# Expert scatter on four row tiles, fed from an output kept in four blocks of 32 partitions

### What is the reference?

```python
def moe_swiglu(h, router_w, router_b, w_gate, w_up, w_down):
    tokens = h.reshape(-1, dm)                     # 256 x 1024
    logits = tokens @ router_w + router_b
    top_logit, top_idx = lax.top_k(logits, TOP_K)  # 2 of 8
    gates = jax.nn.softmax(top_logit, axis=-1)
    ...
    xs = tokens[slot_tok].reshape(n_blocks, MOE_BLOCK, dm)

    def expert_block(args):
        xb, e = args
        return (jax.nn.silu(xb @ w_gate[e]) * (xb @ w_up[e])) @ w_down[e]

    ys = lax.map(expert_block, (xs, block_exp)).reshape(cap, dm)
    ys = ys * slot_gate[:, None].astype(ys.dtype)
    out = jax.ops.segment_sum(ys, slot_tok, num_segments=n_tok)
    return out.reshape(bsz, seq, dm)
```

### What does the change do?

`ys` keeps the layout in which the down product leaves it: 128 partitions, block j of 32 partitions holding the output columns 256j to 256j+255, three groups wide. One ScalarE copy of 128x768 writes it in place of twelve. The scatter becomes 24 products of 32 rows by 128 columns against 32x256, in row tile j, three (g) added up in PSUM for each output piece, so that one scatter is 48 records. GT has to stand in each of the four blocks, so `Gg` repeats the 32 slots of a group four times, six transposes of 128x128 stand where two of 96x128 stood, and the copy to GT is 128x768 in place of 96x256. The scatter of an expert stands in one piece behind the first part of gate and up, and VectorE does the products of that part ahead of the adds. The output leaves in four stores of 256 KB in place of two of 512 KB.

```diff
--- before.py
+++ after.py
@@ -265,10 +265,11 @@
         av = v3(take(512), 2)
         avT = take(512).rearrange("p (b f s) -> p b f s", b=2, f=2)
         xgT = v3(take(KT * CAP), KT)
-        ys = take(1024)
+
+        ys = v3(take(3 * 256), 3)
         G = v3(take(TT * CAP), TT)
-        Gg = v3(take(TT * CAP), TT)
-        GT = v3(take(256), TT)
+        Gg = take(TT * 3 * P).rearrange("p (a g j s) -> p a g j s", a=TT, g=3, j=4)
+        GT = take(TT * 3 * P).rearrange("p (a g t) -> p a g t", a=TT, g=3)
         rt = take(1024)
         sil3 = v3(take(3 * FC), 3)
         av3 = v3(take(3 * FC), 3)
@@ -425,7 +426,7 @@
         prod_ready = flag("prod_ready", 9)
         turn_full = flag("turn_full", 6)
         turned = flag("turned", 6)
-        ys_ready = flag("ys_ready", 2)
+        ys_ready = flag("ys_ready", 1)
         router_s = flag("router_s", 2)
         router_d = flag("router_d", 2)
         router_a = flag("router_a", 1)
@@ -610,7 +611,9 @@
                     do(tt_op(pw[:, 0, 0:n], pw[:, 0, 0:n], pw[:, 0, 0:n], ALU.mult))
                     do(tt_op(pw[:, 0, 0:n], pw[:, 0, 0:n], pw[:, 2, 0:n], ALU.subtract))
 
-        LAST_BANKS = (0, 1, 2, 7)
+        def scatter_place(j, tt, last):
+
+            return (4 * tt + j, 0) if last else (4 + j, 256 * tt)
 
         block = ctx.enter_context(nc.Block())
 
@@ -711,10 +714,11 @@
                 experts(1 + NE, 1)
                 experts(1 + 2 * NE, 2)
                 sp.wait_ge(x_added.sem, 3 * (4 * NE + 4))
-            for tt in range(TT):
-                sp.wait_ge(x_added.sem, 4 * NE + 2 * tt + 2)
-                sp.dma_start(out[tt * P:(tt + 1) * P, :], x[:, tt, :]).then_inc(out_sem, 16)
-            sp.wait_ge(out_sem, 16 * TT)
+            for i in range(4):
+                tt, at = i // 2, 512 * (i % 2)
+                sp.wait_ge(x_added.sem, 4 * NE + i + 1)
+                sp.dma_start(out[tt * P:(tt + 1) * P, at:at + 512], x[:, tt, at:at + 512]).then_inc(out_sem, 16)
+            sp.wait_ge(out_sem, 16 * 4)
 
 
         @block.tensor
@@ -1084,16 +1088,19 @@
                 mm(ps[:, 5, 0:8], ones[:], sel[:, 0:8], start=True, stop=False)
                 mm(ps[:, 5, 0:8], ones[:], sel[:, 8:16], start=False, stop=True).then_inc(router_s.sem, 1)
 
-            def scatter(ve, qs, banks=(7, 3, 7, 3)):
-
-                for q in qs:
-                    if q == 0:
-                        pe.wait_ge(ys_ready.sem, 2 * ve + 2)
-                        pe.wait_ge(gt_ready.sem, ve + 1)
-                    if banks[q] in banks[:q]:
-                        pe.wait_ge(x_added.sem, 4 * ve + q - 1)
-                    mm(ps[:, banks[q], :], GT[0:CAP, q // 2, :], ys[0:CAP, (q % 2) * 512:(q % 2) * 512 + 512],
-                       start=True, stop=True).then_inc(sc_full.sem, 1)
+            def scatter(ve, last=False):
+
+                pe.wait_ge(ys_ready.sem, ve + 1)
+                pe.wait_ge(gt_ready.sem, ve + 1)
+                for tt in range(TT):
+                    for g in range(3):
+                        for j in range(4):
+                            rows = slice(GROUP * j, GROUP * j + GROUP)
+                            b, at = scatter_place(j, tt, last)
+                            ins = mm(ps[:, b, at:at + 256], GT[rows, tt, g, :], ys[rows, g, :],
+                                     start=(g == 0), stop=(g == 2))
+                            if g == 2 and (j % 2 if last else tt):
+                                ins.then_inc(sc_full.sem, 1)
 
             def gather(v):
 
@@ -1179,16 +1186,15 @@
                 def expert(e, last):
                     v, ve = e - 1, e - 1 + ps_no
                     pe.wait_ge(xg_ready.sem, 2 * v + 2)
-                    gate_up(v, 0, (0, 1))
-                    scatter(ve, (0, 1))
-                    gate_up(v, 0, (2,))
-                    scatter(ve, (2, 3))
-                    gate_up(v, 0, (3,))
+                    gate_up(v, 0, range(GUQ))
+                    scatter(ve)
 
                     gate_up(v, 1, (0, 1))
                     pe.wait_ge(x_added.sem, 4 * ve + 4)
                     for tt in range(TT):
-                        ins = pe.transpose(ps[0:CAP, 6, tt * P:(tt + 1) * P], Gg[:, tt, :], ident[:])
+                        for g in range(3):
+                            four = Gg[:, tt, g].rearrange("p j s -> p (j s)")
+                            ins = pe.transpose(ps[:, 5 + tt, g * P:(g + 1) * P], four, ident[:])
                     ins.then_inc(gt_full.sem, 1)
                     turn(v, 0)
                     gate_up(v, 1, (2, 3))
@@ -1217,7 +1223,7 @@
                         expert(e, False)
                 expert(first + NE - 1, True)
 
-                scatter(first + NE - 1 + ps_no, range(4), LAST_BANKS)
+                scatter(first + NE - 1 + ps_no, True)
 
 
             pe.wait_ge(ident_ready.sem, 1)
@@ -1519,13 +1525,8 @@
                         turned_copy(v, 1)
                         gates(v, 2)
                         turned_copy(v, 2)
-                        for j in range(4):
-                            steps_done(act, v, ("d", D_UNITS - 1), (j,))
-                            for g in range(3):
-                                ins = act.copy(ys[GROUP * g:GROUP * g + GROUP, 256 * j:256 * j + 256],
-                                               ps[GROUP * j:GROUP * j + GROUP, 4 + g, 0:256])
-                            if j % 2:
-                                ins.then_inc(ys_ready.sem, 1)
+                        steps_done(act, v, ("d", D_UNITS - 1))
+                        act.copy(ys, ps[:, 4:7, 0:256]).then_inc(ys_ready.sem, 1)
 
                     if ps_no == 0:
                         for e in range(first, first + NE):
@@ -2179,18 +2180,23 @@
                 do(ts(ovf[:], rmx[:, 0:1], float(CAP), None, ALU.is_gt), router_d)
 
             def choose(col, f):
-
+                four = bc(v3(iota[:, 0:CAP], 3), [P, 3, 4, GROUP], 2)
                 for a in range(2):
                     ts(G[:, a, :], iota[:, 0:CAP], rpos[:, a, bass.ds(col, 1)], rsel[:, a, bass.ds(col, 1)],
                        ALU.is_equal, ALU.mult)
-                    ins = ts(Gg[:, a, :], iota[:, 0:CAP], rpos[:, a, bass.ds(col, 1)], rgate[:, a, bass.ds(col, 1)],
+                    ins = ts(Gg[:, a], four, rpos[:, a, bass.ds(col, 1)], rgate[:, a, bass.ds(col, 1)],
                              ALU.is_equal, ALU.mult)
                 ins.then_inc(f.sem, 1)
 
-            def add_pieces(ve, qs, banks=(7, 3, 7, 3)):
-                for q in qs:
-                    dve.wait_ge(sc_full.sem, 4 * ve + q + 1)
-                    tt_op(residual(q), residual(q), ps[:, banks[q], :], ALU.add).then_inc(x_added.sem, 1)
+            def add_pieces(ve, last=False):
+
+                for i in range(4):
+                    dve.wait_ge(sc_full.sem, 4 * ve + i + 1)
+                    if last:
+                        to, piece = v3(residual(i), 2), ps[:, 2 * i:2 * i + 2, 0:256]
+                    else:
+                        to, piece = x[:, :, 256 * i:256 * i + 256], v3(ps[:, 4 + i, :], 2)
+                    tt_op(to, to, piece, ALU.add).then_inc(x_added.sem, 1)
 
             def products(v, q):
                 for r in range(3):
@@ -2200,9 +2206,8 @@
 
             def experts(first, ps_no):
                 choose(0, g_ready)
-                dve.memset(GT[0:CAP], 0.0).then_inc(gt_ready.sem, 1)
-                for hf in range(2):
-                    dve.memset(ys[0:CAP, hf * 512:(hf + 1) * 512], 0.0).then_inc(ys_ready.sem, 1)
+                dve.memset(GT, 0.0).then_inc(gt_ready.sem, 1)
+                dve.memset(ys, 0.0).then_inc(ys_ready.sem, 1)
                 if ps_no == 0:
                     count_overflow()
 
@@ -2212,10 +2217,10 @@
                         dve.wait_ge(gat_full.sem, 2 * v + r + 1)
                         tt_op(xgT[:, 4 * r:4 * r + 4, :], v3(ps[:, r, 0:4 * CAP], 4),
                               bc(pp(1, "ln_ffn", 4 * r, 4), [P, 4, CAP], 2), ALU.mult).then_inc(xg_ready.sem, 1)
-                    add_pieces(ve, range(4))
                     products(v, 0)
+                    add_pieces(ve)
                     dve.wait_ge(gt_full.sem, e)
-                    dve.tensor_copy(GT[0:CAP], v3(ps[0:CAP, 6, 0:2 * P], 2)).then_inc(gt_ready.sem, 1)
+                    dve.tensor_copy(GT, ps[:, 5:7, 0:3 * P].rearrange("p a (g t) -> p a g t", g=3)).then_inc(gt_ready.sem, 1)
                     choose(e - first + 1, g_ready)
                     products(v, 1)
                     products(v, 2)
@@ -2226,7 +2231,7 @@
                 else:
                     with dve.Fori(first, first + NE) as e:
                         expert(e)
-                add_pieces(first + NE - 1 + ps_no, range(4), LAST_BANKS)
+                add_pieces(first + NE - 1 + ps_no, True)
 
             experts(1, 0)
             over = dve.value_load(ovf[0:1, 0:1])
```

### What did one profiled run look like?

One profiled execution on the slowest core, in us unless ns is written; L12 is line 12 of the kernel. 1 busy time (PEld: TensorE's weight loads), 2 busy tenths in 40 slices (PEclk: granted clock), 3 DMA queues, 4 the chain that ended last, 5 costly groups with the idle time before them and its releaser, 6 DMA issues.

```text
span 1537.4 us, 28102 instructions
## 1 busy us (share of the span) xinstructions
PE 1447.5 (94%) x12138; PEld 786.4 (51%) x12138; DVE 442.9 (29%) x886; ACT 212.6 (14%) x478; POOL 212.7 (14%) x418
## 2 busy tenths in 40 slices
PE   7779879999999898989899999999999999999997
PEld 6657765444444775866535345353453534535343
DVE  7997783000000378583310100101001010010100
ACT  2122221000001131221010101001010010100101
POOL 5743238500000225120000000000000000000000
PEclk9897999999999899999899999999999999999998
DMA  7211002444444330202299899998999989999894
GB/s 287 85 56 55 29 28 82 162 150 151 150 150 137 110 119 20 83 14 69 99 345 379 335 380 359 349 385 334 391 345 350 386 333 384 357 349 385 330 391 177
DMA packets 95441, 349.14 MB, mean 227 GB/s; under 512 B 10832, under 2 KB 10832, under 8 KB 95312
## 3 DMA queue, kind: packets, MB, share of 16 engines
q1 hardware_dynamic: 95312, 347.29, 60.8%
HBM read 346.20 MB, written 1.05 MB: 226 GB/s over the span
## 4 chain that ended last, share of the span: by engine, by line
PE 79%; DVE 17%; issue 1%; ACT 1%; POOL 1%; DMA 0%; ACTq 0%; DVEq 0%; SPq 0%; POOLq 0%
PE ps L1134 30%; PE ps L1172 15%; PE ps L1023 10%; PE ps L1050 5%; PE ps L746 3%; PE ps L1095 2%; PE ps L1105 2%; PE ps L993 2%; DVE arena L2001 1%; DVE arena L1983 1%; PE ps L1149 1%; DVE arena L1984 1%; PE ps L885 1%; DVE arena L1880 1%; PE ps L1003 1%
## 5 line engine op out<-in xcount | busy, mean ns | idle before, releaser
L1134 PE MATMUL ps<-ring,arena 128*32 128x512 f32 (+1 forms) x4608 | 464.2, 557 | 1.4 <-DVE arena L2199 0.7
L1134 PEld LDWEIGHTS ps<-ring,arena 128*32 128x32 f32 x4608 | 146.5, 110 | 305.1 <-issue 290.5
L1172 PE MATMUL ps<-ring,arena 128*32 128x256 f32 x4224 | 232.5, 379 | 0.0
L1172 PEld LDWEIGHTS ps<-ring,arena 128*32 128x32 f32 x4224 | 136.9, 110 | 91.5 <-issue 4.8
L1023 PE MATMUL ps<-ring,arena 128*128 128x512 f32 x352 | 156.6, 599 | 2.4 <-DVE arena L2040 1.4
L746 PE MATMUL ps<-arena,ring 128*128 128x256 f32 x576 | 132.2, 390 | 1.9 <-DVE arena L1757 1.9
L746 PEld LDWEIGHTS ps<-arena,ring 128*128 128x128 f32 x576 | 112.0, 196 | 22.4 <-issue 3.2
L2199 DVE TENSOR_TENSOR arena<-arena,ps 128x256 f32<-128x256 f32 (+1 forms) x72 | 27.8, 398 | 318.0 <-ACT arena L1512 318.0
L1023 PEld LDWEIGHTS ps<-ring,arena 128*128 128x128 f32 x352 | 66.7, 192 | 83.1 <-issue 81.8
L2193 DVE TENSOR_TENSOR x<-x,ps 128x512 f32<-128x512 f32 x36 | 24.7, 687 | 253.8 <-PE ps L1095 253.8
L1050 PE MATMUL ps<-ring,arena 128*128 128x512 f32 x176 | 77.4, 593 | 0.7 <-ACT arena L1489 0.7
(11 more groups left out here) (375 smaller groups left out, 1270.3 us busy)
## 6 DMA issues: line engine op xcount, KB each, us to landing
ring<-in_gu_moe SPq DMA_DIRECT2D x352, 512.0 KB, 6.1
ring<-in_d_moe SPq DMA_DIRECT2D x176, 512.0 KB, 7.1
ring<-in_mix_w SPq DMA_DIRECT2D x60, 516.0 KB, 4.2
ring<-in_gu_dense SPq DMA_DIRECT2D x44, 512.0 KB, 3.3
ring<-in_d_dense SPq DMA_DIRECT2D x22, 512.0 KB, 3.4
sw<-in_small_w SPq DMA_DIRECT2D x2, 928.0 KB, 10.3
x<-in_x SPq DMA_DIRECT2D x2, 512.0 KB, 4.9
out_x<-x SPq DMA_DIRECT2D x2, 512.0 KB, 3.9
```

The source lines that it names most:

```text
L1134: ins = mm(o, xgT[:, k, cols(g)], m, start=(k == 0), stop=(k == KT - 1))
L1172: ins = mm(ps[cols(j), 4 + g, 0:256], stationary(q, u, g), w[:, 256 * j:256 * j + 256], start=(u == 0), stop=(u == D_UNITS - 1))
```

### How fast was the old version?

| what | value |
|---|---|
| median of 3 executions | 1534.42 us |
| the profiled execution, its own time | 1539.24 us |
| its span, mean granted clock | 1537.4 us, 0.97 |
| TensorE busy | 1447.5 us (94%) |
| VectorE, ScalarE busy | 442.9 us (29%), 212.6 us (14%) |
| chain that ended last, by engine | PE 79%, VectorE 17%, ScalarE 1% |
| expert stage | from 754.6 us to the end, eight experts |
| ScalarE copies of 128x256 and 128x512 from PSUM | 378 and 586 ns each |
| output stores, 2 of 512 KB | 3.9 us from issue to landing |

### What was predicted before the run?

The prediction took TensorE, which never stops, to bound the expert stage and a serial path of copies, scatter, add and store the end. 7.4 us less at the end and 0.8 inside made about 8 us less: 1526.4 us, range 1520.5 to 1533.

### What happened to the run time?

Run time went down by 0.63%.

The changed kernel takes 1526.67 us (median of 4, 1525.17 to 1528.75), the one before 1535.74 us in the same comparison. The ratio is 0.9937, with a 95% interval of 0.9921 to 0.9952: about 9.7 us less, between 7 and 12. The forecast was 1526.4 us.

A forecast was written before the change was run, and what follows sets the result against it.

The forecast's parts named there:

- The end: Serial path after the experts (copies, scatter, add, store): copies 3.6, scatter and adds 3, last store 0.8, sum 7.4 us less.
- One copy for twelve at the end: Before the last scatter: one 128x768 copy takes about 0.8 us where twelve took 4.50, 3.6 us less.
- The last scatter shorter because TensorE hardly idles: At the end: full clock after under 1 us idle, 48 records in about 3 us, most adds hidden, 3 us less.
- Smaller stores: After the last add: a last store of half the size saves about 0.8 us of 4.2 us.
- The inside of the experts: In each of eight experts: shorter scatter against four more transposes, net 0.1 us less each, 0.8 us in all.
- the 48 records of a scatter: Inside each expert: between 2.6 us and 3.8 us, taken as 3.2 us with the change of tiling.
- Six transposes for GT in place of two: Inside each expert: four more transposes at 0.137 us add 0.55 us.
- Wider GT, Gg and the adds cost nothing: Inside the experts: the copy to GT, wider Gg and adds lie under 10 us of gate and up products, cost nothing.
- The way to slower: Scatter: row tiles not side by side, 0.12 us a record, 5.8 us a scatter, 1550 us; chance of any slower result 0.08.

### Why was the prediction right in its sum, and where its steps missed?

The forecast was 8 us less, 1526.4 us; it became 1526.67 us, 9.7 us less by the ratio. The main cause of the gain is the serial end of the kernel, where one ScalarE copy took the place of twelve: TensorE starts the last scatter 3.7 us sooner and, since it no longer idles 4.57 us, runs it at the full clock, which is 2.5 us more. The traces show 11.3 us less from the first gate and up product of the experts to the end; 6.3 of them are behind the last down product and 5.0 are inside the experts.

That the time came out within 0.3 us is partly luck. The 8 us were taken off 1534.42 us, and the kernel before took 1535.74 us in the comparison. The end gave 6.3 us where 7.4 were forecast, the inside of the experts 5.0 where 0.8 were.

- **One copy for twelve at the end (forecast 3.6 us less).** Right: 0.80 us in place of 4.50, and TensorE starts 3.70 us sooner after the first copy. Inside the experts the copies lie under 10 us of gate and up products and gained nothing: with twelve copies put back into the changed kernel an undisturbed expert took 95.40 us, as with one.
- **The last scatter shorter because TensorE hardly idles (forecast 3 us less).** Right in size, 2.75 us, and in cause. Filler products during the twelve old copies, nothing else changed, brought the old scatter from 6.21 us, the first 5.2 at 0.51 of the clock, to 3.70 us at 1.00, and the stretch from its start to the last add from 6.94 us to 4.43. The changed kernel needs 4.19. So 2.5 us are the clock that the short copy saves, and the row tiles themselves add 0.24 us: the adds start 1.6 us after the scatter and then take 2.58 us for all four. One reading was off without harm: the forecast had all eight records of the old scatter 0.86 us apart, which would be 6.9 us; they took 6.21, because the last of them ran at 1.00 of the clock. The Trainium skill, "TensorE: Matmul & The Clock Gate", Part 1, tells of the two levels, 1.2 GHz after idling and 2.4 GHz once busy; by that rule the traces agree, with 0.51 after 4.57 us of idling, 0.50 after 3.70 us and 1.00 after 1.08 us.
- **Smaller stores (forecast 0.8 us less).** Missed: from the last add to the end it was 4.23 us and became 4.34; with the two old stores in the changed kernel it is 4.04. One of the four stores took 1.50 us to issue, where each of the two old ones took 0.34, and the last left 1.0 us late. The forecast took the time to land for the whole cost of a store. Smaller stores can end sooner where no issue is held: with four stores behind twelve copies the longest issue was 0.53 us and the stretch 3.6 us, against 3.8 to 4.2 us in the four kernels with two stores. What holds an issue is open.
- **The inside of the experts (forecast 0.1 us less each, 0.8 in all).** The direction held, the term was mis-sized, by a factor of seven: an undisturbed expert, from one gather to the next, fell from 96.13 to 95.40 us, and the stage from the first gate and up product to the first copy of the last output from 767.1 to 762.1. Two things were misjudged. First, the 48 records of a scatter were put at 3.2 us, between a bound by columns (2.6) and one by loads (3.8) that was taken from loads of 64 rows; they took 2.81. With half of the moving columns and the same loads a scatter fell to 1.55 us, so the columns bind. Issued one row tile after another, the same products took 5.28 us, so this is shown only for neighbours in the queue that belong to different row tiles. Second, the order was given no value. Put alone into the kernel before it made an undisturbed expert 0.34 us shorter (95.79 us): the scatter in one piece takes 3.63 us in place of twice 1.91, and the gate and up products on both sides are 0.14 us shorter together. There the tiling changes there and back once and not twice; that this is what costs the time is the likely reading, and no run separates it from the other banks that the scatter writes. The order also took away a wait in the first expert, where the products of VectorE came late; there TensorE stood before:

```profile
780.22 10.51 PE L1134 MATMUL ps<-ring,arena 128*32 128x512 f32 x96 [0.72 <-DVE arena L2199]
```

- **Six transposes for GT in place of two (forecast 0.55 us more an expert).** Near: 0.71 us in place of 0.26, 0.45 more. The row tiles took 0.82 us off (3.63 to 2.81). Row tiles and transposes together are thus worth about 0.4 us an expert, and the order 0.34.
- **Wider GT, Gg and the adds cost nothing.** Right in the experts, where no wait for them shows. Ahead of the first gather the wider Gg is in the path and costs 0.7 us: TensorE waited 2.10 us there, where it had waited 1.42.
- **The way to slower: row tiles that don't run side by side, 0.12 us a record, 1550 us.** Issuing the same products one tile after another shows that kernel: 5.28 us a scatter, 0.11 us a record, 1547.4 us. Whether it is the weight load that sets the 0.11 us, as the forecast had it for this case, is open. The forecast put its weight on the other side and was right in that, but it did not name the order of issue, on which this depends; the changed kernel issues the four tiles in turn. The Trainium skill, "TensorE: Matmul & The Clock Gate", Part 3, "The mechanism", says that weight loads are pulled ahead of running products when their row groups don't conflict. By that rule the order in turn should be the quick one; 0.058 us a record in turn and 0.11 us tile by tile agree.

TensorE's waits for the ring in the expert stage were 0.3 us before and 1.7 us after, with a DMA share of 0.94 in both. The last line of the waits of the changed kernel's gate and up products (us in total, times, longest):

```profile
PEld ps L1141 <- DMA ring<-in_gu_moe: 1.7, 4, 0.7
```

That the change gave back some of its gain there is not shown: the kernel before with filler products at its end, whose experts are those of before, waited 2.5 us.

### What carries over to other kernels?

Look at the serial end first: copies that cost nothing seven times in the pipeline cost 3.7 us the eighth time, and 2.5 us more because the clock of the engine behind them fell while it idled; keeping TensorE busy there with unused products won back the second part by itself. Issue row tiles in turn and not one after another, and price them from a run with as many moving columns, not from loads of another height. When work of one kind is scattered in pieces through another, count the breaks between them as a cost of their own.

### What did the runs show of the hardware that I had not expected?

- A float32 record over one 32-row tile, 256 moving columns, costs 0.11 us when the tiles are issued one after another. A record of 96 rows and 512 columns takes 0.43 us, 0.21 per 256 columns. So for the same 256 columns a record in a small tile took half the time even without neighbours of other tiles, and four tiles in turn gained a factor of 1.9 on top and not 4. What sets the 0.11 us is open.
- ScalarE copies of 32x256 from PSUM take 0.36 us each by their records either way, but twelve of them in a row took 3.63 us within their own partitions and 4.50 us when they moved to other partitions. Within their own partitions they overlap: three copies of one block of 32 partitions start 0.27 us apart, and 0.37 us passes only where the next block begins. With a new block to write each time all start 0.37 to 0.38 us apart. Why isn't shown.
- After 4.57 us of idling the last scatter ran its first 5.2 us at 0.51 of the clock and took 6.21 us; in another kernel with the same copies the clock was 0.52 over the whole of it and took 7.09 us; the same products take 3.70 us at the full clock. After 3.70 us of idling the last scatter on row tiles ran 2.4 us at 0.50 and took 4.34 us in place of 2.87. So such a gap cost between 1.5 and 3.4 us.
- Each issue of two stores of 512 KB took 0.34 us in four kernels. Among four stores of 256 KB one issue took 1.50 us, and 1.59 us in the kernel with half of the moving columns; with twelve copies the longest was 0.53 us, though the adds came as close together.
